# A float32 copy of the gate/up weights in PSUM as the source of VectorE's low part

## The edit

For steps 14 to 153 ScalarE first copies the source of the operand, unrounded, into PSUM bank 6 or 7 in turn, and then writes w_hi as before; VectorE takes that copy in place of the SBUF source. The copy waits for the low part of step s - 2, which read the same bank. As VectorE no longer reads the sums and the raw weights of these steps, GpSimd's next sum and the next weight load wait for w_hi where they waited for w_lo.

```diff
+        IN_PSUM = 2 * len(PRODUCTS)
+
+        def w_copy(s):
+            return ps[:, 6 + s % 2, :].rearrange("p (c n) -> p c n", c=KH)
...
             def next_load(k):
 
-                sp.wait_ge(s_w_lo, LAST_OF[LOADS[k - 2]] + 1)
+                sp.wait_ge(s_w_hi if k >= 4 else s_w_lo, LAST_OF[LOADS[k - 2]] + 1)
                 load(k)
...
             def w_high(s):
 
                 m = STEPS[s][2]
-                if s >= SLOTS:
-                    act.wait_ge(s_mm, s - SLOTS + 1)
                 if len(W_PARTS[m]) > 1:
                     act.wait_ge(s_w_sum, counts["sums"][s])
                     src = sum_place(s)[:]
                 else:
                     wait_raw(act, s)
                     src = w_part(s, 0)
+                if s >= IN_PSUM:
+                    act.wait_ge(s_w_lo, s - 1)
+                    act.wait_ge(s_n, 2 * DC)
+                    act.activation(w_copy(s), src, ACT.Copy)
+                if s >= SLOTS:
+                    act.wait_ge(s_mm, s - SLOTS + 1)
                 act.activation(w_hi[s % SLOTS][:], src, ACT.Copy).then_inc(s_w_hi, 1)
...
             def w_low(s):
 
                 m = STEPS[s][2]
-                src = sum_place(s)[:] if len(W_PARTS[m]) > 1 else w_part(s, 0)
+                if s >= IN_PSUM:
+                    src = w_copy(s)
+                else:
+                    src = sum_place(s)[:] if len(W_PARTS[m]) > 1 else w_part(s, 0)
                 dve.wait_ge(s_w_hi, s + 1)
                 dve.tensor_tensor(w_lo[s % SLOTS][:], src, f(w_hi[s % SLOTS][:]), ALU.subtract).then_inc(s_w_lo, 1)
...
                     if n >= EARLY + 3:
-                        pool.wait_ge(s_w_lo, SUM_STEPS[n - 3] + 1)
+                        pool.wait_ge(s_w_hi if SUM_STEPS[n - 3] >= IN_PSUM else s_w_lo, SUM_STEPS[n - 3] + 1)
```

## What the kernel has to compute

```python
def swiglu(x, wg, wu, wd):
    return (jax.nn.silu(x @ wg) * (x @ wu)) @ wd      # x 1040 x 1024, wg and wu 1024 x 2816

h = h + 0.5 * swiglu(rmsnorm(h, g_ffn1[layer]), w1_gate[layer], w1_up[layer], w1_down[layer])
```

## Baseline

| | |
|---|---|
| time, median of 3 runs | 997.1 us (993.62 to 1000.59) |
| the profiled execution's own time | 988.96 us |
| its span on the slowest core (core 2) | 987.2 us |
| PE busy | 922.4 us (93%) |
| DVE busy | 693.6 us (70%) |
| ACT busy | 408.4 us (41%) |
| POOL busy | 359.6 us (36%) |
| granted TensorE clock, median of cores 0 to 3 / 4 to 7 | 0.947 / 0.980 |

### Its profile

The page is one execution under the profiler, slowest core; times in us unless marked ns, Lnnn a source line. Parts: engine busy times, 40 slices in busy tenths (PEclk is TensorE's granted clock), DMA queues, the critical chain, the costliest instruction groups (busy, mean ns, idle before and its releaser), DMA issues.

```text
span 987.2 us, 15947 instructions; the slowest of 8 cores (964.8 to 987.2 us)
## 1 busy us (share of the span) xinstructions
PE 922.4 (93%) x6599; PEld 870.8 (88%) x6599; DVE 693.6 (70%) x783; ACT 408.4 (41%) x584; POOL 359.6 (36%) x208
## 2 busy tenths in 40 slices
PE   1769999989999899989999999999999999989997
PEld 1669899989999899989999999999999987568886
DVE  5998967676887868686678656544574956369863
ACT  5443233233323234233336433333431555577662
POOL 2984652645375655654140000000212420045331
PEclk9998888879999999999999999999999999988887
DMA  8004264642625373641467955555543535569960
GB/s 255 12 1 128 90 168 136 214 163 99 202 109 186 120 253 126 227 163 53 163 245 226 305 169 160 188 194 174 193 130 140 177 154 214 202 215 330 327 245 22
DMA packets 48856, 169.79 MB, mean 172 GB/s; under 512 B 6760, under 2 KB 8336, under 8 KB 37008
## 3 DMA queue, kind: packets, MB, share of 16 engines
q1 hardware_dynamic: 48752, 168.76, 50.5%
q0 software_dynamic: 32, 0.01, 0.0%
HBM read 133.30 MB, written 35.46 MB: 171 GB/s over the span
## 4 chain that ended last, share of the span: by engine, by line
PE 70%; DVE 15%; issue 5%; DMA 3%; ACT 2%; POOL 0%; SPq 0%; DVEq 0%; POOLq 0%; ACTq 0%
PE ps L755 22%; PE ps L756 21%; PE ps L757 21%; DVE w_lo L1572 4%; DVE act_sums L1598 2%; DMA wd_dram<-wd_raw 2%; DVE x_lo L1565 2%; DVE c L1583 1%; PE ps L1065 1%; DVE n_f L1701 1%; DVE n_lo L1688 1%; PE ps L1080 1%; DMA d_in<-wd_dram 1%; DMA w_raw<-in_w_gate_dram 1%; DVE b L1559 1%
## 5 line engine op out<-in xcount | busy, mean ns | idle before, releaser
L755 PE MATMUL ps<-x_hi,w_hi 128*128 128x260 f32 x1232 | 364.9, 296 | 31.7 <-DVE w_lo L1572 22.5
L756 PE MATMUL ps<-x_lo,w_hi 128*128 128x260 f32 x1232 | 359.6, 292 | 0.0
L757 PE MATMUL ps<-x_hi,w_lo 128*128 128x260 f32 x1232 | 358.7, 291 | 0.0
L755 PEld LDWEIGHTS ps<-x_hi,w_hi 128*128 128x128 f32 x1232 | 246.0, 200 | 40.0 <-DVE w_lo L1572 27.3
L757 PEld LDWEIGHTS ps<-x_hi,w_lo 128*128 128x128 f32 x1232 | 246.9, 200 | 0.0
L756 PEld LDWEIGHTS ps<-x_lo,w_hi 128*128 128x128 f32 x1232 | 246.7, 200 | 0.0
L1964 POOL TENSOR_TENSOR w_sum<-w_raw 128x512 f32<-128x512 f32 x110 | 167.1, 1528 | 157.0 <-DVE w_lo L1572 122.2
L755 PE MATMUL ps<-a_hi,d_hi 128*128 128x260 f32 x616 | 175.1, 284 | 1.5 <-DVE a_lo L1610 1.3
L757 PE MATMUL ps<-a_hi,d_lo 128*128 128x260 f32 x616 | 174.6, 283 | 0.0
L756 PE MATMUL ps<-a_lo,d_hi 128*128 128x260 f32 x616 | 174.4, 283 | 0.0
L1583 DVE TENSOR_TENSOR c<-c,ps 128x520 f32<-128x520 f32 x176 | 117.6, 688 | 53.3 <-PE ps L757 46.2
(11 more groups left out here) (222 smaller groups left out, 1301.3 us busy)
## 6 DMA issues: line engine op xcount, KB each, us to landing
raw<-in_w_slabs_dram SPq DMA_DIRECT2D x33, 1024.0 KB, 9.1
a_in<-act_dram SPq DMA_DIRECT2D x35, 520.0 KB, 5.6
d_in<-wd_dram SPq DMA_DIRECT2D x25, 512.0 KB, 4.6
act_dram<-act_sums SPq DMA_DIRECT2D x11, 1040.0 KB, 7.8
wd_raw<-in_w_down_dram SPq DMA_DIRECT2D x11, 1024.0 KB, 12.1
wd_dram<-wd_sum SPq DMA_DIRECT2D x11, 1024.0 KB, 8.4
w_raw<-in_w_gate_dram SPq DMA_DIRECT2D x10, 1024.0 KB, 6.2
w_raw<-in_w_up_dram SPq DMA_DIRECT2D x10, 1024.0 KB, 6.1
```

Source lines behind the costliest of these rows:

```text
L755: pe.matmul(o, wh, xh, start=first, stop=False)
L756: pe.matmul(o, wh, xl, start=False, stop=False)
L757: return pe.matmul(o, wl, xh, start=False, stop=last)
```

## Expected

The prediction took TensorE to set the pace in the gate/up products, waiting only for w_lo behind VectorE. Winning 12 us of 16.9 us of waits and 1 us of half-speed clock gave 997.1 - 13 = 984 us, range 975 to 994 us.

## Measured

The kernel now needs 0.75% less time.

The changed kernel takes 991.1 us (988.92 to 993.76) where the kernel before takes 997.1 us (993.62 to 1000.59), 9 executions each: a ratio of 0.9925, 95% interval 0.9897 to 0.9953. That is 6 us, a small but real gain.

A forecast was written before the change was run, and what follows sets the result against it.

The forecast's parts named there:

- What bounds the stage: Gate/up products, about 90 to 520 us: TensorE sets the pace and waits only for w_lo, 16.9 us in 14 waits.
- The length of the pass: VectorE's w_lo pass, with one PSUM operand: 0.69 us estimated, so a long pass loses 1.0 to 2.1 us.
- The 0.61 us: VectorE's w_lo pass at its best on the chain of waits, against 1.7 to 2.8 us at its worst.
- ScalarE's added pass: ScalarE copy of about 631 ns per step for 140 of 154 steps, some 88 us; ScalarE was 41% busy.
- The forecast's route to 1005 us: Copy makes w_hi 0.63 us later in three steps of seven; 1005 us if VectorE passes on a fifth and waits stay.
- The releases: GpSimd's next sum and the weight loads are released by w_hi, a pass earlier; no time was given.
- The pauses: TensorE's 16.9 us of waits for w_lo: 12 us won, about 1.2 us left at each of two, another 2.5 us left.
- The half-speed spell: Half-speed clock spell at 411 us, after the wait of 1.97 us: may go too, for 1 us.
- the sum's total: Whole kernel: 12 us of waits plus 1 us of clock spell won, 997.1 - 13 = 984 us.

## Looking back

### Why the prediction was right in direction and range, and where its sum missed

The main cause of the measured outcome: taking one operand of VectorE's low-part pass from PSUM removes its collisions with GpSimd's sums (worst pass 2887 to 695 ns, mean 1036 to 686 ns), which removes most of TensorE's pauses for the operand (23.3 to 6.3 us on core 6). Before, 440 of 1120 passes took over 0.8 us, each of them beside a GpSimd instruction; in the changed kernel none did, though 463 ran wholly beside one. With ScalarE's copies made but not read the kernel took 986.2 us, and with the copies read, on the same chip, 968.4 us. On three chips with a clock near full speed the whole change was worth 12 to 16 us by the medians; in the measured comparison 6 us remained (997.1 to 991.1 us, ratio 0.9925), beside a lower granted TensorE clock.

- **What bounds the stage.** The prediction said that TensorE sets the pace and waits only for the low part, behind VectorE. The runs agree: with VectorE making only a quarter of the low part, and no copies, the kernel took 958 to 962 us against 979 to 981 us before (ratios 0.979 to 0.981).
- **The length of the pass.** Forecast 0.69 us with one PSUM operand, measured 686 ns, the greatest 695 ns. The 0.61 us that the forecast took for a pass at its best is a piece of the chain of waits; the least whole pass takes 0.68 us.
- **ScalarE's added pass.** Forecast 631 ns for each of 140 steps; measured a median of 597 ns, and 73 us more of ScalarE busy time on the slowest core, where some 88 us were forecast. The copies alone, with VectorE still reading SBUF, made the kernel 0.6% slower (1.0058, interval 1.0023 to 1.0094). The forecast's route to 1005 us was that the added pass makes w_hi, the high part, later and VectorE hands the delay on. It exists: VectorE's idle time for w_hi between 90 and 520 us is 57.7 us before, 72.3 us with the copies alone and 80.5 us in the full change. But in the full change its shorter passes outweighed it.
- **The releases.** The prediction noted that GpSimd and the loads are released a pass earlier and gave it no time. With the releases taken back the changed kernel took 963.3 us, with them 964.8 us: nothing that can be measured.
- **The pauses.** Forecast 16.9 us down to about 5; measured 2.2 to 6.3 us on the eight cores in the measured comparison. Part of that short figure is owed to the slower TensorE, which asks for its operands later: at a clock of 0.99 to 1.00 the changed kernel waits 6 to 13 us per core, where it waits 21 to 26 us with the copies unread.
- **The half-speed spell.** The forecast gave 1 us for the spell behind one of the pauses. Such spells did go: between 90 and 520 us the eight cores together have 24 stretches at half clock before and one after.
- **The step that failed: the sum's total, "997.1 - 13 = 984 us", which leaves the rest of the clock as it was.** The time was 991.1 us, within the range of 975 to 994 us but with half the gain; that the range held it is in part luck, as no term stood for what took the other half. The sum took the clock as something that could only get better (a half-speed spell that "may go too, for 1 us"). In the measured comparison it was worse: in all nine executions the changed kernel's cores had a mean clock of 0.89 to 0.93, while the one profiled execution of before had 0.94 to 0.98. On three chips later, with the changed kernel's cores at 0.965 to 0.992 in the profiled executions, the same change won 1.3%, 1.4% and 1.7% (968.4 against 980.2 us, 964.4 against 978.7, 964.8 against 980.5), so there the 13 us were right in size.

Where the missing time went is read from traces and was not tried by a run of its own. On core 6, between 90 and 520 us, the pauses for the low part fell by 17.0 us and the busy time for about as many matmuls (3279 and 3271) rose by 17.1 us, at a clock of 0.87 in place of 0.98. At 0.81 a full 40 us holds 303 matmuls, at 1.00 it holds 335, so TensorE-bound work takes 11% longer there. The same changed kernel, core 6, spans 988.9 us at a mean clock of 0.902 and 958.4 us at 0.983 on the last of the three chips. Between these two occasions the kernel before differs by 16.6 us (997.1 and 980.5 us) and the changed kernel by 26.3 us (991.1 and 964.8 us): the measured comparison took 9.7 us more from the changed kernel, which is what its gain lacks (15.7 - 6.0). That this share is all clock is an inference, since the clocks of the nine timed executions of before are not on record.

What is not settled is why the clock was lower there. Dense work on all cores is not enough: in the profiled executions of the changed kernel on three chips all eight cores had 0.99 to 1.00 between 90 and 520 us, with TensorE busy for 417 to 424 of 430 us. Nor are the added ScalarE passes: those executions had them too, and with the copies alone the clock stayed at 0.98. Nor is either of them needed: in the profiled execution of before, cores 0 to 3 stood at 0.81 from 90 to 205 us. Neither the changed kernel nor one of the two loads alone met the clock of the measured comparison again in a profiled execution, so whether the changed kernel draws a lower clock there than the kernel before, and by which load, was not tried. Putting pauses back is no remedy at full clock: with 15 waits of TensorE put into the changed kernel the clock fell between 90 and 520 us, from 0.99 to 0.88 on core 0 and from 1.00 to 0.94 on core 6, and the profiled time rose from 966.0 to 1038.8 us. "TensorE: Matmul & The Clock Gate" of the Trainium skill, section "Seeing it yourself", tells of a peak-current limiter that takes a whole die to 13/16 (81.2%) under dense matmuls on several cores. The level agrees with the 0.81 of the rows. Its being there whenever all cores are dense does not: the measurement decides, and three chips granted 0.99 to 1.00 through the dense stage on all eight cores.

### What to carry to other kernels

When a VectorE pass with two SBUF operands is at times three or four times its least duration, look at what GpSimd does in those moments; here, moving one operand to a free PSUM bank by a ScalarE that had time to spare removed the tail. Read the spread of a group and not its mean: here the median never moved. Before a gain in a TensorE-bound stage is added up in full, read the granted clock of each core, and repeat the comparison at another time and on another chip: the same change was worth 0.75% in one comparison and 1.3 to 1.7% in three others.

### What the runs showed of the hardware

- A VectorE pass of 128 x 128 with two SBUF operands takes 292 ns at the median and up to 2.49 us in a kernel where GpSimd sums beside it; of 128 x 512 up to 2.89 us: what the collision adds at its worst, 2.2 us, does not shrink with the pass. The mean of the small pass was 589 ns, twice its median.
- ScalarE writes 128x512 float32 to PSUM in 597 ns and to SBUF (rounded) in 629 ns. "ScalarE: Activation LUTs" of the Trainium skill, section "Step-by-step: what each stage is for", calls PSUM the quicker destination for ScalarE; the trace agrees, by 5%, though the two writes also differ in the rounding.
- Some pauses of TensorE are followed by half the clock. In the kernel before, a pause of 1.97 us ending at 409.7 us is followed by matmuls spaced 0.22 us apart from 411 to 414.5 us, half of full speed (the 1.2 GHz level). That core has three such stretches between 90 and 520 us, for 14 waits. With pauses of up to 6.8 us put in, each core has 9 to 13.
- The level of 0.81 does not always take all cores of a die. In one profiled execution of the changed kernel cores 2 and 3 stood at 0.81 from 850 to 940 us while cores 0 and 1, of the same die, had 0.99 and 0.98. In another, of the changed kernel with pauses put in, cores 0 to 3 had 0.81 for 143 to 153 us and cores 4 to 7 had none.
- The same kernel, core 6, in two executions: 988.9 us at a mean clock of 0.902 and 958.4 us at 0.983.
